# Reordering the opening stage of a hybrid decoder layer: modulation rows in quarters, the norm of x in columns

## What was changed

- The rows of the modulation are no longer made by a whole block in one go, but by quarters that stand between bias banks and between the two slabs, and they belong to the block after the one whose slabs are multiplied.
- The columns of a block, and its tiles of h, are made one block ahead of the slabs that use them.
- The slabs of a block are multiplied within that block's turn and no longer one turn later.
- The sum of squares of x comes out with tokens on the partitions (64 products of one column in place of 16 of 512), the root and its correction work on 128x4 numbers, and four transposes of a broadcast column spread the result over the partitions.
- GpSimd subtracts for the low part of a slab ahead of its bias steps. The order of the loads comes out as before.

Declarations of tiles and semaphores, and GpSimd's `pick` matrix, are left out of the diff here.

```diff
...
@@ -614,11 +611,14 @@
             sp.dma_start(col[:], columns_in).then_inc(cols_in, 16)
             for t in range(TT):
                 sp.dma_start(x_t[:, 4 * t:4 * t + 4, :], x_turned[:, 4 * t:4 * t + 4, :]).then_inc(x_landed[t], 16)
+            for q in range(4):
+                load_ring(q)
             for b in range(MOD_BLOCKS):
-                for q in range(4):
-                    load_ring(4 * b + q)
                 load_slab(2 * b)
                 load_slab(2 * b + 1)
+                if b + 1 < MOD_BLOCKS:
+                    for q in range(4):
+                        load_ring(4 * (b + 1) + q)
             def load_bias(it):
 
                 sp.dma_start(bm_of(it), bias_h[it // TT][:, it % TT, :]).then_inc(bias_landed[it % BM_SLOTS], 16)
...
@@ -824,10 +821,10 @@
             for i in range(BIAS_FIRST):
                 bias_steps(i)
             for b in range(MOD_BLOCKS):
+                low(2 * b)
+                low(2 * b + 1)
                 for i in range(BIAS_BLOCK):
                     bias_steps(BIAS_FIRST + BIAS_BLOCK * b + i)
-                low(2 * b)
-                low(2 * b + 1)
             for s in range(2 * SG, PROJ_SLABS):
                 low(s)
 
...
@@ -971,17 +968,16 @@
                 pe.wait_ge(step_used, 4 * i + 4)
                 pe.sem_inc(bias_done, 1)
 
-            def mod_rows_of(b):
-
-                for q in range(4):
-                    g = 4 * b + q
-                    pe.wait_ge(ring_landed[g % 4], 16 * (g // 4 + 1))
-                    if q == 0 and b >= 1:
-                        pe.wait_ge(mul_ready, b)
-                    for j in range(4):
-                        last = nc.tensor.matmul(psum[32 * j:32 * j + 32, MOD_BANK, :], c_pad[:, 4 * q + j, :], mod_ring[:, g % 4, j, :],
-                                                start=q == 0, stop=q == 3)
-                    last.then_inc(ring_used, 1)
+            def mod_rows_of(b, q):
+
+                g = 4 * b + q
+                pe.wait_ge(ring_landed[g % 4], 16 * (g // 4 + 1))
+                if q == 0 and b >= 1:
+                    pe.wait_ge(mul_ready, b)
+                for j in range(4):
+                    last = nc.tensor.matmul(psum[32 * j:32 * j + 32, MOD_BANK, :], c_pad[:, 4 * q + j, :], mod_ring[:, g % 4, j, :],
+                                            start=q == 0, stop=q == 3)
+                last.then_inc(ring_used, 1)
 
             def mod_columns_of(b):
 
...
@@ -991,18 +987,19 @@
                                             start=True, stop=True)
                 last.then_inc(cols_done, 1)
 
-            def first_slabs(b):
-
-                for s, stage, tiles in ((2 * b, STAGE["s0"], 1), (2 * b + 1, STAGE["s1"], 4)):
-                    wait_lo(pe, s)
-                    for k in range(KS):
-                        kt = KS * b + k
-                        pe.wait_ge(h_ready, kt + 1)
-                        for t in range(tiles):
-                            cols = slice(0, KW) if tiles == 1 else slice(P * t, P * t + P)
-                            o = psum[0:KW, KI_BANK, :] if tiles == 1 else psum[:, QI_BANK + t, :]
-                            last = three(o, *weights(s % RING, k, cols), h_hi[:, kt, :], h_lo[:, kt, :], kt == 0, kt == KD - 1)
-                    last.then_inc(slab_used, 1)
+            def first_slab(s):
+
+                b = s // 2
+                stage, tiles = (STAGE["s0"], 1) if s % 2 == 0 else (STAGE["s1"], 4)
+                wait_lo(pe, s)
+                for k in range(KS):
+                    kt = KS * b + k
+                    pe.wait_ge(h_ready, kt + 1)
+                    for t in range(tiles):
+                        cols = slice(0, KW) if tiles == 1 else slice(P * t, P * t + P)
+                        o = psum[0:KW, KI_BANK, :] if tiles == 1 else psum[:, QI_BANK + t, :]
+                        last = three(o, *weights(s % RING, k, cols), h_hi[:, kt, :], h_lo[:, kt, :], kt == 0, kt == KD - 1)
+                last.then_inc(slab_used, 1)
 
             pe.wait_ge(start_ready, 1)
             nc.tensor.matmul(psum[:, BIAS_BANK[0], 0:1], start_row[0:1, :], ones[0:1, 0:1], start=True,
...
@@ -1011,26 +1008,44 @@
             for q in range(TT):
                 bias_bank(q)
                 pe.wait_ge(xsq_ready, 4 * q + 4)
-                for j in range(4):
-                    last = nc.tensor.matmul(psum[32 * j:32 * j + 32, XSUM_BANK, :], ones[:, 0:32], x_sq[:, 4 * q + j, :],
-                                            start=q == 0, stop=q == TT - 1)
+                for k in range(4 * q, 4 * q + 4):
+                    for t in range(TT):
+                        last = nc.tensor.matmul(psum[:, XSUM_BANK + t, 0:1], x_sq[:, k, P * t:P * t + P], ones[:, 0:1],
+                                                start=k == 0, stop=k == KD - 1)
             last.then_inc(xsum_done, 1)
-            pe.wait_ge(consts, 1)
-            pe.wait_ge(xrows_ready, 1)
-            nc.tensor.matmul(psum[:, XALL_BANK, :], pick[:], x_rows[:], start=True, stop=True).then_inc(xall_done, 1)
-            for i in range(TT, BIAS_FIRST):
-                bias_bank(i)
             pe.wait_ge(c_ready, 1)
+            bias_bank(4)
+            mod_rows_of(0, 0)
+            pe.wait_ge(rstd_ready, 1)
+            pe.wait_ge(ident_ready, 1)
+            for t in range(TT):
+                last = nc.tensor.transpose(psum[:, XALL_BANK, P * t:P * t + P], stat[:, 2, t:t + 1].to_broadcast([P, P]), ident[:])
+            last.then_inc(xall_done, 1)
+            mod_rows_of(0, 1)
+            bias_bank(5)
+            mod_rows_of(0, 2)
+            bias_bank(6)
+            mod_rows_of(0, 3)
+            mod_columns_of(0)
+            bias_bank(7)
             for b in range(MOD_BLOCKS):
                 i = BIAS_FIRST + BIAS_BLOCK * b
-                mod_rows_of(b)
+                more = b + 1 < MOD_BLOCKS
+                if more:
+                    mod_rows_of(b + 1, 0)
                 bias_bank(i)
+                if more:
+                    mod_rows_of(b + 1, 1)
                 bias_bank(i + 1)
-                mod_columns_of(b)
+                if more:
+                    mod_rows_of(b + 1, 2)
+                first_slab(2 * b)
+                if more:
+                    mod_rows_of(b + 1, 3)
+                first_slab(2 * b + 1)
+                if more:
+                    mod_columns_of(b + 1)
                 bias_bank(i + 2)
-                if b >= 1:
-                    first_slabs(b - 1)
-            first_slabs(MOD_BLOCKS - 1)
 
             h = (h_hi, h_lo)
 
...
@@ -1390,35 +1405,48 @@
                 act.wait_ge(bias_copied, i + 1)
                 act.dma_start(bias_s[P * i:P * i + P, :], bias_out[:, i % 2, :]).then_inc(bias_stored[i % 2], 16)
 
+            def mod_rows_copy(b):
+                act.wait_ge(ring_used, 4 * b + 4)
+                if b >= 1:
+                    act.wait_ge(cols_done, b)
+                nc.scalar.activation(mod_rows[:], psum[:, MOD_BANK, :], ACT.Copy).then_inc(rows_copied, 1)
+
+            def h_block(b):
+                act.wait_ge(mul_ready, b + 1)
+                act.wait_ge(xn_ready, KS * b + KS)
+                h_high(0, 2 * b, x_t[:, 2 * b, :], h_hi)
+                h_high(0, 2 * b + 1, x_t[:, 2 * b + 1, :], h_hi)
+
             for q in range(TT):
                 act.wait_ge(x_landed[q], 16)
                 for k in range(4 * q, 4 * q + 4):
                     nc.scalar.activation(x_sq[:, k, :], x_t[:, k, :], ACT.Square).then_inc(xsq_ready, 1)
                 bias_store(q)
+            act.wait_ge(consts, 2)
             act.wait_ge(xsum_done, 1)
-            nc.scalar.activation(x_rows[:], psum[:, XSUM_BANK, :], ACT.Copy).then_inc(xrows_ready, 1)
-            act.wait_ge(consts, 1)
+            nc.scalar.activation(stat[:, 1, 0:TT], psum[:, XSUM_BANK:XSUM_BANK + TT, 0], ACT.Sqrt, bias=eps_c[:],
+                                 scale=1.0 / D).then_inc(root_ready, 1)
+            bias_store(4)
             act.wait_ge(xall_done, 1)
-            nc.scalar.activation(x_root[:], psum[:, XALL_BANK, :], ACT.Sqrt, bias=eps_c[:], scale=1.0 / D).then_inc(root_ready, 1)
-            for i in range(TT, BIAS_FIRST):
-                bias_store(i)
+            nc.scalar.activation(x_rstd[:], psum[:, XALL_BANK, :], ACT.Copy).then_inc(xrstd_ready, 1)
+            bias_store(5)
+            bias_store(6)
+            mod_rows_copy(0)
             split(0)
             split(1)
+            h_block(0)
+            bias_store(7)
             for b in range(MOD_BLOCKS):
                 i = BIAS_FIRST + BIAS_BLOCK * b
-                act.wait_ge(ring_used, 4 * b + 4)
-                if b >= 1:
-                    act.wait_ge(cols_done, b)
-                nc.scalar.activation(mod_rows[:], psum[:, MOD_BANK, :], ACT.Copy).then_inc(rows_copied, 1)
                 bias_store(i)
                 bias_store(i + 1)
-                act.wait_ge(mul_ready, b + 1)
```

(62 more changed lines are left out.)

## What the kernel has to compute

```
c_act = silu(c)
mod = c_act @ w_mod + b_mod                      # w_mod: 2048 x 12288
shift1, scale1, gate1, shift2, scale2, gate2 = split(mod, 6)
h = rms_norm(x, g_pre_mix) * (1 + scale1) + shift1   # x: 512 x 2048
proj = h @ w_in                                  # w_in: 2048 x 6224
...
bias = rel_bias[t5_bucket(pq - pos_sel)]         # 32 buckets, 8 heads
```

## Baseline

| | before |
|---|---|
| median of 3 runs | 2372.08 us |
| the profiled execution | 2371.97 us |
| its span | 2370.2 us, granted clock 0.988 |
| TensorE busy | 2294.2 us (97%) |
| VectorE, ScalarE, GpSimd busy | 1443.2, 899.4, 578.3 us |
| first product of modulation rows starts | 38.36 us |
| last group of modulation rows starts | 144.40 us |
| TensorE busy from 165 to 170 us, between the opening stage and the next | 1.67 us |
| TensorE waits in 0 to 185 us: longest, for the first bias steps | 9.0 us |
| the same, for quarters of w_mod | 3.0 us in 2 waits |

### Its profile

How to read it: one execution, slowest core, us unless ns; L and a number is a source line. 1 busy time by engine, 2 the same in 40 slices (tenths; PEclk the granted TensorE clock), 3 DMA queues, 4 the chain that set the end, 5 groups by cost and what they waited for, 6 DMA issues and landing times.

```text
span 2370.2 us, 33973 instructions
## 1 busy us (share of the span) xinstructions
PE 2294.2 (97%) x13060; PEld 1932.7 (82%) x13060; DVE 1443.2 (61%) x1788; ACT 899.4 (38%) x1187; POOL 578.3 (24%) x344
## 2 busy tenths in 40 slices
PE   5989999999999999889999999999999999999998
PEld 1558787888778788789999999999888888888886
DVE  6649884993247564887777777775544333333335
ACT  4334425222337322754444444444322223222222
POOL 6544444444347000000000000002999300000000
PEclk8999999999999999999999999999999999999999
DMA  8977664333232485233333333334766445444443
GB/s 309 369 276 260 237 224 119 98 90 97 80 113 84 144 316 187 107 125 134 134 133 133 133 133 133 133 133 164 251 219 218 159 136 204 135 144 139 140 122 140
DMA packets 129760, 391.21 MB, mean 165 GB/s; under 512 B 18320, under 2 KB 19984, under 8 KB 117520
## 3 DMA queue, kind: packets, MB, share of 16 engines
q1 hardware_dynamic: 115408, 347.65, 42.6%
q10 hardware_dynamic: 9664, 25.70, 2.7%
q0 software_dynamic: 4608, 16.78, 2.4%
HBM read 356.25 MB, written 33.57 MB: 164 GB/s over the span
## 4 chain that ended last, share of the span: by engine, by line
PE 56%; DVE 0%; ACT 0%; DVEq 0%; issue 0%; PEldq 0%; ACTq 0%
PE psum L902 19%; PE psum L904 18%; PE psum L903 18%; PE psum L1326 0%; ACT sq_end L1363 0%; DVE x_in L2481 0%; DVEq L231 0%; DVE raw L2263 0%; DVE w_lo L2244 0%; DVE y L2463 0%; DVE u_st L2370 0%; DVE stat L1830 0%; DVE stat L1834 0%; DVE stat L1832 0%; DVE stat L1831 0%
## 5 line engine op out<-in xcount | busy, mean ns | idle before, releaser
L2271 DVE TENSOR_TENSOR w_lo<-raw,w_hi 128x1024 fp32r<-128x1024 f32 x128 | 174.7, 1365 | 423.5 <-ACT w_hi L1651 423.5
L902 PE MATMUL psum<-w_hi,uin_hi 128*128 128x512 f32 x1024 | 409.2, 400 | 0.0
L904 PE MATMUL psum<-w_hi,uin_lo 128*128 128x512 f32 x1024 | 404.2, 395 | 0.0
L903 PE MATMUL psum<-w_lo,uin_hi 128*128 128x512 f32 x1024 | 402.0, 393 | 0.0
L820 POOL TENSOR_TENSOR w_lo<-raw,w_hi 128x1024 fp32r<-128x1024 f32 (+1 forms) x96 | 258.8, 2701 | 339.8 <-ACT w_hi L1356 339.8
L1651 ACT ACTIVATE w_hi<-raw 128x1024 fp32r<-128x1024 f32 x128 | 135.7, 1060 | 489.8 <-PE psum L904 475.5
L902 PE MATMUL psum<-T_hi,w_hi 128*128 128x256 f32 x1024 | 289.0, 282 | 4.4 <-DVE w_lo L2244 4.4
L903 PE MATMUL psum<-T_lo,w_hi 128*128 128x256 f32 x1024 | 288.6, 282 | 0.0
L904 PE MATMUL psum<-T_hi,w_lo 128*128 128x256 f32 x1024 | 288.6, 282 | 0.0
L1356 ACT ACTIVATE w_hi<-raw 128x1024 fp32r<-128x1024 f32 (+1 forms) x128 | 129.2, 1013 | 348.3 <-PE psum L904 314.8
L902 PE MATMUL psum<-h_hi,w_hi 128*128 128x512 f32 (+1 forms) x592 | 237.2, 401 | 6.7 <-issue 4.0
(11 more groups left out here) (329 smaller groups left out, 4453.6 us busy)
## 6 DMA issues: line engine op xcount, KB each, us to landing
raw<-in_w_mlp_down SPq DMA_DIRECT2D x128, 512.0 KB, 3.9
raw<-in_w_in SPq DMA_DIRECT2D x88, 512.0 KB, 3.7
mod_ring<-in_w_mod_first SPq DMA_DIRECT2D x32, 1024.0 KB, 9.8
mod_slab<-in_w_mod SPq DMA_DIRECT2D x32, 1024.0 KB, 5.2
raw<-in_w_up_units SPq DMA_DIRECT2D x64, 512.0 KB, 4.5
unit_odd<-in_w_up_units SPq DMA_DIRECT2D x64, 512.0 KB, 5.0
uin<-u_s SPq DMA_DIRECT2D x128, 256.0 KB, 4.2
raw<-in_w_out SPq DMA_DIRECT2D x32, 512.0 KB, 5.8
```

The source lines that it names most:

```text
L902: nc.tensor.matmul(o, a_hi, b_hi, start=first, stop=False)
L903: nc.tensor.matmul(o, a_hi, b_lo, start=False, stop=False)
L904: return nc.tensor.matmul(o, a_lo, b_hi, start=False, stop=last)
L2271: V.tensor_tensor(w_lo[:, slot, :, :], raw[:, slot, :, :], w_hi[:, slot, :, :].bitcast(F32), ALU.subtract).then_inc(down_lo, 1)
```

## Forecast, written ahead of the run

TensorE was taken to bound the first 170 us, with DMA nearly as full. New waits of 28 us plus 2 us for the last bank, less 5 us at the start and 1 us of DMA waits, gave +24: 2396 us, range 2381 to 2411.

## Timing with the edit

The kernel now needs 2.2% more time.

The changed kernel takes 2423.3 us (median of 4, 2420.19 to 2427.95), the kernel before 2371.44 us in the same comparison. The ratio is 1.0223, 95% interval 1.0192 to 1.0254: slower by 52 us. The profiled executions span 2426.1 and 2370.2 us, 55.9 us apart.

The account below looks back on a forecast made before the run.

Parts of the forecast that it names:

- TensorE bounds the stage, and only the time that it waits counts: First 170 us: TensorE bounds, busy 85.87 of 92 us from 60 to 152 us; only its waiting counts.
- The thin sum of x costs 3 us more, and the first columns come 5 us sooner: Start: 64 thin matmuls cost about 3 us more after the last square; block 0's columns done near 43, not 48 us.
- A new wait in each block behind the factors and h: Each of 8 blocks: TensorE waits about 3.5 us for bias steps behind mod_columns and h_block, 28 us in all.
- Such waits are all that the blocks lose: Blocks: TensorE's own work stays near 15 us a block, so nothing covers the new waits; falling clock only lengthens the range.
- The last bank behind the last slab costs 2 us more: End of the opening stage: the last bank holds up ScalarE's copies for the next stage, 2 us more.
- The sum: Whole kernel: new waits and last bank, less the gains at the start and on DMA waits, make +24 us: 2396 us.
- the old DMA waits: Opening stage: 1 us of TensorE's earlier waits for DMA goes away, counted as a gain.

## Looking back

### Why the prediction was right in direction and wrong in size

The forecast was 2396 us, 24 us slower than 2372, within 2381 to 2411; the kernel took 2423.3 us, 52 us slower. The cause is double, and each part was undone by itself. First, the sum of x, as 128 instructions with one column each, ran at the lower clock and ended at 48.04 us instead of 28.19. Second, in each block VectorE made the steps of the next bias bank only behind its work on the factors and h, and TensorE waited for them. With the norm of x alone put back to its old form the next stage starts 18.0 us earlier; with only VectorE's order changed, so that in each block the steps of one bias bank stand ahead of the work on h, 22.1 us earlier; with both, 40.0 of the 56.8 us by which it was late. The ratios to the kernel before are 1.0172 (1.0140 to 1.0204), 1.0141 (1.0112 to 1.0170) and 1.0058 (1.0038 to 1.0077), in place of 1.0223 (1.0192 to 1.0254). The first of these intervals overlaps with that of the changed kernel, so for the norm the traces carry the reading and not the times.

- **TensorE bounds the stage, and only the time that it waits counts.** The first half is right, the second wrong. Of the 55.9 us between the spans, 39.7 are TensorE being busy longer (2333.9 for 2294.2 us): 22.7 of them on the sum of x (four times 6.96 us, before 5.15 us in all), the rest, which no run took apart, shows as products at the lower clock and as banks that got their steps one by one. DMA's share, 0.97 in the blocks before, fell to 0.75 to 0.82 in most windows of 20 us, and TensorE's 3.0 us of waits for quarters of w_mod are gone.
- **The thin sum of x costs 3 us more, and the first columns come 5 us sooner.** This is the step that failed. The columns came 11.5 us later, although three banks fewer stood ahead of them (3.6 us, at 0.83 us and a drain of 0.37 each). The 3 us are what the 32 instructions of the last quarter cost at 0.12 us each, as the columns' own products do at full clock, less the 1.07 us of the old ones; and the forecast took the clock to stay up. Each instruction took 0.22 us. An estimate from the trace: at 0.12 us each the four quarters and the three banks between them, 1.07 us apiece with their gaps, would take 18.6 us from 15.28 us on, and the sum would end near 34 us. So some 6 of the 19.9 us are the thin form itself, which outlasts the squares that the old sum waited for, and some 14 are the clock. With wide products put between them the same eight instructions took 1.71 us before the clock rose and 0.95 after. The Trainium skill, "TensorE: Matmul & The Clock Gate", section "What's actually happening", says that "the default state is throttled, and activity releases the throttle". The trace agrees for wide products (at the start of the kernel before, ten of a bank's twelve instructions took 1.47 us at 13.80 us and a whole bank 0.83 at 19.56, with sixteen wide instructions of the sum and one bank between them), but 33 us of one-column products with banks between them, without idle time of more than 0.24 us, did not release it.
- **A new wait in each block behind the factors and h.** Right, and nearly right in size for a block at full clock: forecast 3.5 us on 15 us, measured 18.27 for 15.06, of which 2.22 us are the wait before the bank and 0.7 the bank's own stretch from 0.83 to 1.53 us. Only two of the seven blocks are that short; three others took 19.8 to 20.6 us, with banks of 1.5 to 2.2 us in them, and two took 24. With VectorE's order alone changed a plain block took 16.37 us.
- **Such waits are all that the blocks lose.** Too small. From block 0's columns to block 7's the kernel took 144.9 us for 103.2; less the 7.1 us of one pair of slabs that moved there (107.14 to 114.28 us in the kernel before), 34.6 us are lost, where seven waits of 3.5 us are 24.5. The waits for steps themselves are no more than that, 21.9 us: 4.13 in the first block, 6.63 in the one with softplus, and 2.22 in each of the other five. Softplus, which followed block 3's h and cost nothing while slabs covered it, made the wait of 6.63 us; moved away (with the other two edits in place) it gave 4.4 us of wait and 5.3 us of block. Block 0's factors held TensorE up for 1.9 us. And the clock fell in some of the gaps: the granted clock over these seven blocks is 0.89, with 0.74 from 60 to 80 us and 0.83 from 120 to 140. The forecast named this only as a lengthening of the range, and no run took it apart from the waits that come before it.
- **The last bank behind the last slab costs 2 us more.** Too large. The next stage waits 3.78 us for 3.33, with the bank, its copy and one split ahead of the copies that it needs. From block 7's columns to the next stage it took 23.3 us for 19.7. With three more banks (3.6 us) and a pair of slabs less (7.1 us) in there, that stretch lost 7.1 us: 4.0 us of waits for the last banks' steps, 0.45 of this hold-up, and for the rest a passage at the lower clock (0.78 granted over the stretch), which no run took apart.
- **The sum.** 15.1 us at the start (11.5 and the three banks), 34.6 in the blocks and 7.1 at the end are the 56.8 us by which the next stage starts later. The forecast had -5 at the start, 24.5 for seven waits, and 4.5 for the eighth, the last bank and the old DMA waits together. Of the 33 us between them 20 are the start. 3.6 of those 20 are the three banks, which the forecast counted as gained when the columns came sooner, though they only moved behind them.

That the loss of the start and that of the blocks add without feeding each other is shown, in one trace of each kernel (18.0 and 22.1 against 40.0). What the remaining 16.8 us are is shown only in part: with both edits TensorE still waits 14.7 us for steps behind the start, where the kernel before has 0.9, and only one of these waits (softplus, 4.7 us) was removed by a run of its own.

### What to carry to other kernels

When work is moved one turn ahead on the engine that sets the time, list what each helper engine does between its inputs and its next delivery, with durations, and lay that beside what now covers it. Here 4.6 us of VectorE work was free under slab products and cost 3.2 us a block without them, and an unrelated small routine behind it cost 4.4 us of wait in its block. A different order of one engine's calls, without any other edit, gave back 22 us. Replacing few wide products by many thin ones must be priced for all of them, not for those behind the last input alone, and at the clock that the thin ones will have: here 0.22 us each and not 0.12.

### What the runs showed of the hardware

- In the changed kernel one-column products kept TensorE 97% busy from 20 to 50 us (29.05 of 30 us) and the clock was at its lower level all that time, as the durations say. The window's granted clock reads 1.00 there, while banks in it took 1.47 us and not 0.83; the kernel before reads 1.00 from 12 to 17 us too, where ten of a bank's twelve instructions took 1.47 us. The durations of a known product are the better witness at the start of a kernel.

The window of the kernel after:

```profile
20.00:50.00 30.00, 29.05 (x159) 24.30 (x163) 1.90 (x5) 8.04 (x14) 5.51 (x4) 1.00 0.30 121
```

- An operation of VectorE on 128x2 elements, 0.16 us elsewhere, took 2.20 us where GpSimd's subtraction had started just ahead of it, and ended together with it; TensorE waited 1.88 us for it before the rows of block 1. The timeline of the kernel after:

```profile
59.70 2.34 POOL L817 TENSOR_TENSOR w_lo<-raw,w_hi 128x1024 fp32r<-128x1024 f32 x1 [0.42 <-ACT w_hi L1371]
59.86 2.20 DVE L1933 SCALAR_TENSOR_TENSOR mul<-mod,col 128x2 f32<-128x2 f32 x1
```

The Trainium skill, "SBUF — State Buffer", section "SBUF: two separate sides", describes an exclusive lock on a port pair between a GpSimd instruction that reads SBUF and a VectorE operation with two inputs in SBUF, held for the whole instruction. The trace agrees: 59.86 + 2.20 is 62.06 us, and GpSimd's ended at 62.04. The change put that subtraction there, ahead of GpSimd's own steps. In the kernel with the norm of x put back the same operation came at 46.41 us, when GpSimd ran nothing, and took 0.16 us; no run moved the subtraction alone.
